# A hybrid encoder trunk on one core: the first mixer's gate projections and output products dealt between retention's steps

## The chip, the cores and the metric

One core of a Trainium2 chip runs the whole kernel in one launch. The metric is the device time in microseconds, the median of several runs. Engines are named as the profile does: PE is TensorE, DVE is VectorE, ACT is ScalarE, POOL is GpSimd, SP is SyncE.

## The reference, cut to what matters

All arithmetic is fp32. There are 256 prompt tokens and 32 sample tokens, two layers, a model width of 1024. Layer 0 (below) has mLSTM and retention heads behind one input and one output projection, layer 1 a gated DeltaNet; each layer ends in a mixture of 32 experts with 4 groups, two experts a token.

```python
def ab_mixer(h, pos, w_in, gate_bias, w_out, norm_a, norm_b, c0, n0, m0, s0):
    qa, ka, va, oa, ia, fa, qb, kb, vb, gb = split_cols(h @ w_in, AB_SPLITS)
    ...
    ya, c1, n1, m1 = mlstm_scan(qa, ka, va, ig, lf, c0, n0, m0)
    ya = rmsnorm(ya, norm_a) * sigmoid(oa)
    qb = rotary(qb, pos); kb = rotary(kb, pos) * DK_B ** -0.5
    yb, s1 = retention_scan(qb, kb, vb, s0)
    yb = rmsnorm(yb, norm_b) * silu(gb)
    return concatenate([ya, yb], -1) @ w_out, c1, n1, m1, s1

def step(s, inp):                      # retention, one block of tokens
    att = einsum('bhtd,bhsd->bhts', qc, kc) * dmat
    o = einsum('bhts,bhse->bhte', att, vc) + q_dec * einsum('bhtd,bhde->bhte', qc, s)
    s = c_dec * s + einsum('bhsd,bhse->bhde', kc * k_dec, vc)
    return s, o

x = x + ab_mixer(rmsnorm(x), ...)
x = x + hier_moe(rmsnorm(x))           # top-1 group, top-2 experts in it: silu(x Wg) * (x Wu) @ Wd
```

## The kernel before, in words

The tokens lie in three tiles: 0 and 1 with 128 prompt tokens, 2 with the 32 sample tokens. Tiles 0 and 1 share one running state, tile 2 has its own. Each engine has its own program, written out in order by hand; events (semaphores) join them. TensorE's two lanes, `L0` (emptied by VectorE) and `L1` (emptied by ScalarE), have two banks each: opening a bank waits until all but the last one of that lane are emptied. A `background` lane takes gate projections, banks 6 and 7 the output products.

The first mixer's input weights come in eight pieces of 512 columns through four slots of `W`. Pieces 2 to 7 are projected with the tokens on the output's partitions (`project_tokens`): 8 steps of 128 rows, two instructions of 512 columns each for tiles 0 and 1, 64 of 32-column weights for tile 2. The mLSTM loop runs over the three tiles, with pieces 4 to 7 laid beside it (`BESIDE`). The last mLSTM tile ends with tile 0's part of piece 7, retention's gates.

Then a second loop runs retention, tile by tile: VectorE rotates the tile's queries and keys (`rotate`, 12 instructions), TensorE transposes them, VectorE and ScalarE copy them out, TensorE multiplies scores, VectorE multiplies the decay in, TensorE transposes the result, ScalarE copies it, TensorE multiplies by the values and updates the state (`half`). The norm of each head (`head_norm`) needs squares from ScalarE and a root from GpSimd, then the SiLU gates; the scaled result is transposed (`finish_half`). In tile 0 the rest of piece 7 (tiles 2 and 1) lies between. In tiles 1 and 2 the output products of the tile before (`output_part`, 8 steps, both column halves in each) lie half ahead of the tile and half behind it. Tile 1's sum, the sample tile's output (`output_sample`), the transposes of X for the router and the logits of the three tiles follow.

SyncE's queue issues 2 MB weight matrices in a fixed order, each behind the event that frees its slot. `FIRST_SLOT` gives the places of the first twelve expert matrices: experts 0 to 3, each with gate, up and down. Slot 6 is `TM`, where tile 0's tokens lie; slot 7 lies over tile 2's tokens; slot 5 is the scratch of retention; slots 0 and 1 hold the output weights. Before, the order was

```python
sp.wait_ge(*piece_done[10 * l + 7])
first(0, 1)
first(0, 2)                          # layer 0
sp.wait_ge(*scratch_free[l])         # tile 2's result transposed
first(1, 0)
sp.wait_ge(*piece_done[10 * l + 8])  # both: the sample tile's output done
first(1, 1)
sp.wait_ge(*piece_done[10 * l + 9])
first(1, 2); first(2, 0); first(2, 1)
sp.wait_ge(states_out, l + 1)
sp.wait_ge(ss_ready.sem, 6 * l + 6)
first(2, 2)
sp.wait_ge(m["gate_used"], 3)        # first expert's gate products done
first(3, 0)
```

and after that a ring: each matrix is loaded when the expert before it in its slot is used. A layer loads 96 matrices.

Of the kernel before, what the change touches and what calls it, by code (L numbers as in the profile page):

```python
# [15 lines left out]
ALU = mybir.AluOpType  # L16
# [3 lines left out]
P = 128  # L20
# [117 lines left out]
def trunk(nc, a):  # L138

    with ExitStack() as ctx:  # L140
# [48 lines left out]
        early_half = heads4(ws[:, 2048:2560])  # L189
        state1 = hs[:, 0:1024].rearrange("p (h n) -> p h n", n=P)  # L190
# [65 lines left out]
        def small(w):  # L256
# [48 lines left out]
        names = ["z_ready", "tm_dve", "tm_act", "exp_in", "exp_out", "lf_ready", "diag_ready", "gm_ready",  # L305
# [5 lines left out]
                 "hn_out", "tail_rows_clear", "router_w", "blank", "masked", "conv_used", "out_ready", "small_ready", "rows_diag", "rows_wide", "hss_act", "y_done", "gates_ready", "out_taken", "inv_ready"]  # L311
# [29 lines left out]
        def _(pe):  # L341
# [116 lines left out]
            def output_part(t, k):  # L458

                if k == 0:  # L460
                    y_transposed()
                    if t:
                        E["out_taken"].wait(pe)
                    elif not side.filled:
                        for p in range(2):
                            piece_in[p].wait(pe, 16)
                    side.emptied(pe)
                n, c = N_TOK[t], COL[t]
                for p in range(2):
                    w = W[:, p, :].rearrange("p (k n) -> p k n", k=KT)  # L470
                    last = mm(banks[6 + p][:n, :], zT[:, k, c:c + n], w[:, k, :], k == 0, k == KT - 1)
                if k == KT - 1:
                    E["out_ready"].mark(last)
# [11 lines left out]

            def to_tokens(t, groups):
                n, c = N_TOK[t], COL[t]
                for g in groups:
                    lane = lanes[g % 2]
                    bank = lane.open(pe)  # L490
                    for j in range(4):
                        last = flip(bank[:n, j * P:j * P + P], zT[:, 4 * g + j, c:c + n], P)
                    lane.close(last)
                E["tm_dve"].wait(pe)
                E["tm_act"].wait(pe)
# [162 lines left out]
            def layer_ab():  # L658
# [10 lines left out]
                for t in range(TILES):  # L669
# [15 lines left out]
                    project_tokens(beside[3])  # L685
                    finish_half(t, 0)

                E["z_ready"].wait(pe)
                for t in range(TILES):
                    n, c = N_TOK[t], COL[t]  # L690
                    if t:
                        for k in range(4):
                            output_part(t - 1, k)
                    E["rot_ready"].wait(pe)
                    for g, base in ((0, 0), (1, 4)):
                        bank = lanes[g].open(pe)
                        for h in range(4):
                            last = flip(bank[:, h * P:h * P + n], rot(base + h)[:n], n)
                        lanes[g].close(last)
                    E["qkT_dve"].wait(pe)  # L700
                    E["qkT_act"].wait(pe)
                    half(t, 1, lambda h: ab_q[:, h, :n], lambda h: ab_k[:, h, :n], 16)
                    if t:
                        for k in range(4, 8):
                            output_part(t - 1, k)
                    else:
                        project_tokens([(7, 2, _ALL), (7, 1, _ALL)])
                        E["z_ready"].wait(pe)
                    finish_half(t, 1)
                scratch_free.append((L1.full.sem, L1.full.made))  # L710
                flip_x(0)
                y_transposed()
                output_sample()
                for p in range(2):
                    piece_done.append((L0.full.sem, L0.full.made))
# [2161 lines left out]
```

## Time and profile before

| | us |
|---|---|
| three runs | 1446.86, 1448.92, 1461.91 |
| median | 1448.92 |
| profiled execution, first to last instruction | 1456.3 |
| mean granted clock of TensorE in it | 0.887 of full |
| TensorE busy | 1144.0 (79%) |
| VectorE, ScalarE, GpSimd busy | 471.0, 251.4, 65.4 |
| HBM traffic over the span | 311 GB/s |

The profiled execution has no time of its own in the list of runs; its span lies 7.4 us above their median. In the profile, "busy" is the time that instructions of an engine cover; `PEclk` and "clock" are the granted share of TensorE's 2.4 GHz; the DMA share is the mean over 16 engines. Nearly all matrix products stand under one line, L343, the transposes under L346, most of VectorE's under L1607: they are helpers, so tiles and times tell the steps apart.

### The profile page before, as it was taken

What the parts mean: (1) busy time and instruction counts of PE and PEld (TensorE: products, weight loads), DVE (VectorE), ACT (ScalarE), POOL (GpSimd) and SP (SyncE); (2) the same over time, 40 slices, a digit from 0 to 9 for tenths busy, and PEclk for the clock granted to TensorE, in tenths of its full rate; (3) what the DMA queues carried; (4) which work ended last, traced back from release to release, by engine and by line L of the source; (5) the groups of instructions that cost most, each with busy time, mean ns of one, the idle gap of its engine ahead of it and who ended that gap; (6) DMA issues with size and microseconds to landing.
All of it is one profiled execution on the core that took longest, in us unless ns stands there. A gap on an engine that the chain in (4) does not pass through costs nothing.

```text
span 1456.3 us, 27754 instructions
## 1 busy us (share of the span) xinstructions
PE 1144.0 (79%) x11710; PEld 723.3 (50%) x11710; DVE 471.0 (32%) x1210; ACT 251.4 (17%) x636; POOL 65.4 (4%) x100
## 2 busy tenths in 40 slices
PE   8999889966685775776799989799767666768674
PEld 6645546643353443443478766556434434434342
DVE  1024345532231221322344646535413213212123
ACT  2123214110110010101232423222101101010101
POOL 2001101010000000000100001010000000000001
PEclk9999899988887987988899999999979879888788
DMA  9752234999999999999933302238999999999995
GB/s 283 170 100 90 99 123 153 425 411 427 428 430 428 429 428 429 428 429 428 354 122 118 118 3 103 89 140 349 424 427 423 428 430 427 431 426 431 426 431 232
DMA packets 54146, 453.87 MB, mean 312 GB/s; under 512 B 5680, under 2 KB 6480, under 8 KB 29760
## 3 DMA queue, kind: packets, MB, share of 16 engines
q1 hardware_dynamic: 52176, 448.35, 76.4%
q0 software_dynamic: 1904, 4.58, 1.2%
q8 instruction: 49, 0.80, 0.2%
q14 instruction: 17, 0.14, 0.0%
HBM read 449.55 MB, written 3.35 MB: 311 GB/s over the span
## 4 chain that ended last, share of the span: by engine, by line
PE 49%; DMA 42%; DVE 4%; issue 3%; ACT 1%; SPq 1%; POOL 0%; DVEq 0%; ACTq 0%; POOLq 0%
PE bank L343 48%; DMA W<-in_moe_w_up 41%; PE bank L346 2%; SPq L2586 1%; DMA X<-in_x_prompt 0%; DVE W L1607 0%; DVE HN L1607 0%; DVE gain L1607 0%; DVE HT L1607 0%; DVE W L1627 0%; DVE HN L1627 0%; POOL sm L2681 0%; DVE zT L2428 0%; ACT TM L1470 0%; DVE gain L1619 0%
## 5 line engine op out<-in xcount | busy, mean ns | idle before, releaser
L343 PE MATMUL bank<-W,zT 128*32 128x256 f32 (+1 forms) x6272 | 503.4, 450 | 245.2 <-DMA W<-in_moe_w_up 211.5
L343 PEld LDWEIGHTS bank<-W,zT 128*32 128x32 f32 (+1 forms) x6272 | 258.4, 127 | 448.6 <-issue 340.7
L2423 DVE TENSOR_TENSOR zT<-zT,bank 64x256 f32<-64x256 f32 x64 | 27.1, 423 | 482.1 <-ACT zT L1562 481.9
L343 PE MATMUL bank<-W,HT 128*32 128x128 f32 (+1 forms) x768 | 135.1, 397 | 2.5 <-ACT TM L1302 2.3
L343 PE MATMUL bank<-HT,W 128*128 128x288 f32 x512 | 126.9, 408 | 0.0
L1562 ACT ACTIVATE zT<-bank 64x256 f32<-64x256 f32 x64 | 24.1, 377 | 496.7 <-PE bank L343 496.7
L343 PEld LDWEIGHTS bank<-HT,W 128*128 128x128 f32 x512 | 96.4, 190 | 26.7 <-DMA W<-in_ab_w_in 0.5
L343 PEld LDWEIGHTS bank<-zT,HN 128*128 128x128 f32 (+1 forms) x832 | 98.4, 194 | 9.8 <-issue 8.5
L343 PE MATMUL bank<-zT,HN 128*128 128x128 f32 (+1 forms) x832 | 101.3, 281 | 1.2 <-DVE HN L1607 0.9
L343 PEld LDWEIGHTS bank<-W,HT 128*32 128x32 f32 (+1 forms) x768 | 62.1, 142 | 58.5 <-issue 54.5
L343 PE MATMUL bank<-zT,HT 128*32 128x256 f32 (+1 forms) x256 | 73.9, 537 | 16.4 <-DVE zT L2433 16.4
L2433 DVE COPY zT<-bank 32x256 f32<-32x256 f32 x128 | 53.3, 416 | 89.7 <-PE bank L343 87.2
L1570 ACT COPY zT<-bank 32x256 f32<-32x256 f32 x128 | 46.6, 364 | 151.1 <-PE bank L343 149.5
L343 PEld LDWEIGHTS bank<-zT,HT 128*32 128x32 f32 (+1 forms) x256 | 27.9, 159 | 59.3 <-issue 59.3
L343 PEld LDWEIGHTS bank<-const,zT 64*128 64x128 f32 (+2 forms) x340 | 37.2, 172 | 28.2 <-issue 27.0
L343 PE MATMUL bank<-const,zT 64*128 64x64 f32 (+3 forms) x340 | 47.6, 289 | 0.4 <-DVE zT L2221 0.4
L1556 ACT ACTIVATE zT<-bank,gcol 128x128 f32<-128x128 f32 x64 | 18.3, 368 | 162.4 <-PE bank L343 162.4
L2458 DVE TENSOR_TENSOR X<-X,bank 128x512 f32<-128x512 f32 x64 | 41.0, 685 | 4.1 <-PE bank L343 3.7
L2680 POOL TENSOR_SCALAR sm<-sm 128x1 f32<-128x1 f32 (+3 forms) x21 | 5.4, 258 | 685.7 <-ACT zT L1234 466.4
L343 PE MATMUL bank<-W 32*32 32x32 f32 (+3 forms) x1352 | 27.9, 199 | 10.4 <-issue 5.0
L343 PEld LDWEIGHTS bank<-W 32*32 32x32 f32 (+3 forms) x1352 | 23.9, 111 | 20.6 <-issue 10.4
L2452 DVE TENSOR_TENSOR X<-X,bank 32x256 f32<-32x256 f32 x64 | 26.5, 415 | 15.6 <-PE bank L343 14.1
(283 smaller groups left out, 854.1 us busy)
## 6 DMA issues: line engine op xcount, KB each, us to landing
W<-in_moe_w_gate SPq DMA_DIRECT2D x62, 2048.0 KB, 17.8
W<-in_moe_w_up SPq DMA_DIRECT2D x62, 2048.0 KB, 22.3
W<-in_moe_w_down SPq DMA_DIRECT2D x62, 2048.0 KB, 20.9
W<-in_ab_w_in SPq DMA_DIRECT2D x8, 2048.0 KB, 16.3
W<-in_c_w_in SPq DMA_DIRECT2D x8, 2048.0 KB, 10.9
W<-in_ab_w_out SPq DMA_DIRECT2D x2, 2048.0 KB, 7.7
TM<-in_moe_w_gate SPq DMA_DIRECT2D x2, 2048.0 KB, 16.7
zT<-in_moe_w_up SPq DMA_DIRECT2D x2, 2048.0 KB, 15.8
```

Source lines behind the costliest of these rows:

```text
L343: return nc.tensor.matmul(out, lhsT, rhs, start=start, stop=stop)
L346: return nc.tensor.transpose(out, src, ident[:n, :n])
L1556: nc.scalar.activation(xg[:, k, :], banks[1][:, (k - 4) * P:(k - 3) * P], ACT.Copy, scale=gcol[:, 4 + l, k:k + 1]).then_inc(m["xg_act"] if ...
L1562: nc.scalar.activation(sg[u % 2], banks[2 + u % 2][0:64, 0:2 * P], ACT.Silu).then_inc(m["silu"], 1)
L1570: ins = nc.scalar.copy(ys[BLK * u:BLK * u + BLK, 256 * c:256 * c + 256], banks[5 + u % 2][BLK * c:BLK * c + BLK, 0:256])
L2423: v.tensor_tensor(hid[u % 2], sg[u % 2], banks[2 + u % 2][64:128, 0:2 * P], ALU.mult).then_inc(m["hidden"], 1)
L2433: ins = v.tensor_copy(ys[BLK * u:BLK * u + BLK, 256 * c:256 * c + 256], banks[5 + u % 2][BLK * c:BLK * c + BLK, 0:256])
L2452: ins = v.tensor_tensor(x, x, banks[4][32 * q:32 * q + 32, 0:256], ALU.add)
L2458: v.tensor_tensor(x, x, banks[(5, 6, 7, 4)[i]][:, :], ALU.add).then_inc(m["added"], 1)
L2586: sp.dma_start(slots[k], flat).then_inc(moe[l]["w_in"][k], 16)
L2680: do(nc.gpsimd.tensor_scalar(src, src, scale, EPS, ALU.mult, ALU.add))
```

## The change

In the first mixer alone, and in the routing behind it:

- TensorE's order is written out: piece 7 of all tiles and the output products of tile 0 are dealt in small groups between the steps of retention, instead of lying ahead of, between and behind the tiles. The transposes of the last mLSTM tile's result move behind tile 0's retention products.
- The rotations of tiles 1 and 2 are made early, tile 2's into `gain`. VectorE takes tile 0's queries ahead of the last mLSTM tile's norm.
- Tile 1's output is computed by column halves, in banks 4 and 5, most of it after the last retention tile, with the sample tile's output and the first router logits in between; it is added by halves.
- The transposes of X and the logits of tiles 0 and 2 move ahead of tile 1's sum; before, all three tiles followed it.
- SyncE loads into `TM` (slot 6) as soon as tile 0's result is scaled, and into slot 7 right behind slot 5.
- GpSimd takes the norms of tiles 0 and 2 around its wait for the stored states.

```diff
@@ TensorE, layer_ab
-                    project_tokens(beside[3])
-                    finish_half(t, 0)
+                    if t < 2:
+                        project_tokens(beside[3])
+                        finish_half(t, 0)
                 E["z_ready"].wait(pe)
-                for t in range(TILES):
...
+                rotated_flips(0)
+                project_tokens([(7, 0, (0, 1))])
+                retention_scores(0)
+                project_tokens([(7, 0, (2, 3))])
+                retention_turn(0)
+                project_tokens([(7, 0, (4,))])
+                retention_values(0)
+                project_tokens([(7, 0, (5, 6, 7))])
+                finish_half(2, 0)
+                project_tokens([(7, 2, _ALL)])
+                finish_half(0, 1)
+                project_tokens([(7, 1, range(6))])
+                rotated_flips(1)
+                project_tokens([(7, 1, (6, 7))])
+                retention_scores(1)
+                output_step(0)
+                retention_turn(1)
+                output_step(1)
+                retention_values(1)
+                for k in range(2, 5):
+                    output_step(k)
+                finish_half(1, 1)
+                rotated_flips(2)
+                output_step(5)
+                retention_scores(2)
+                output_step(6)
+                retention_turn(2)
+                output_step(7)
+                retention_values(2)
+                background.emptied(pe)
+                E["yT_act"].wait(pe)
+                output_columns(1, 0, range(4), 4)
+                finish_half(2, 1)
                 scratch_free.append((L1.full.sem, L1.full.made))
+                E["out_taken"].wait(pe)
                 flip_x(0)
-                y_transposed()
+                E["out_ready"].mark(output_columns(1, 0, range(4, 8), 4))
+                E["yT_act"].wait(pe)
                 output_sample()
-                for p in range(2):
-                    piece_done.append((L0.full.sem, L0.full.made))
+                piece_done.append((L0.full.sem, L0.full.made))
+                output_columns(1, 1, range(4), 4)
+                flip_x(2)
+                E["router_w"].wait(pe)
+                router_logits(0)
+                router_logits(2)
+                E["out_ready"].mark(output_columns(1, 1, range(4, 8), 4))
+                piece_done.append((E["out_ready"].sem, E["out_ready"].made))
...
+            def output_columns(t, p, ks, first):
+                w = W[:, p, :].rearrange("p (k n) -> p k n", k=KT)
+                for k in ks:
+                    last = mm(banks[first + p][:, :], zT[:, k, COL[t]:COL[t] + P], w[:, k, :], k == 0, k == KT - 1)
+                return last
...
@@ ScalarE, layer_ab
+                keys_T(0)
+                scores_T(P)
+                y_squares(P, 1, GAM[0])
+                take_tokens([(7, 0, _ALL)])
+                E["ret_gates"].mark(act.nop())
+                y_T(2, 0)
+                take_tokens([(7, 2, _ALL)])
+                y_T(0, 1)
+                keys_T(1)
+                take_tokens([(7, 1, _ALL)])
+                E["ret_gates"].mark(act.nop())
+                scores_T(P)
...
+                x_ready.wait(act)
+                squares(0)
+                y_T(2, 1)
+                take_x(0)
+                x_ready.wait(act)
+                squares(2)
@@ VectorE, layer_ab
+                    if t == 2:
+                        queries_T(0)
                     head_norm(t, (0,), (4, 20), 0, src=tok[t])
                     signal(E["tile_done"])
                 E["z_ready"].wait(dve)
...
+                retention(0, lambda: rotate(2, GAM[1], (0,)))
+                rotate(1, GAM[1], (0,))
+                E["ret_gates"].wait(dve)
+                head_norm(0, (1,), (4, 20), 1, src=tok[0])
+                signal(E["tile_done"])
+                rotate(1, GAM[1], (1,))
+                signal(E["rot_ready"])
+                rotate(2, GAM[1], (1,))
+                signal(E["rot_ready"])
+                queries_T(1)
+                retention(1)
+                signal(E["state_done"])
+                E["ret_gates"].wait(dve)
+                head_norm(1, (1,), (4, 20), 1, src=tok[1])
+                signal(E["tile_done"])
+                queries_T(2)
+                retention(2)
+                signal(E["state_done"])
+                add_output(0)
+                head_norm(2, (1,), (4, 20), 1, src=tok[2])
+                signal(E["tile_done"])
+                take_x(0)
+                add_columns(0)
+                add_output_sample()
+                take_x(2)
+                clear_logits()
+                take_logits(0)
+                take_logits(2)
+                add_columns(1)
+                signal(x_ready)
@@ SyncE, experts
                     first(0, 2)
+                    sp.wait_ge(E["tile_done"].sem, 4)
+                    first(2, 0)
                 sp.wait_ge(*scratch_free[l])
...
                 first(1, 0)
+                if not l:
+                    first(2, 1)
@@ GpSimd
+            norm_tile(0)
             pool.wait_ge(out_written.sem, 16 * 8)
             nc.gpsimd.sem_inc(states_out, 1)
+            norm_tile(2)
             for l in range(2):
-                for t in (1,) if l else range(TILES):
-                    norm_tile(t)
+                norm_tile(1)
```

The new helpers `rotated_flips`, `retention_scores`, `retention_turn` and `retention_values` hold the steps of the old loop and of `half`, unchanged; `output_step(k)` is `output_part(0, k)`; VectorE's `retention` is its old `half` without the mLSTM parts, and `add_columns(p)` adds one half of tile 1's output.

## Rows read from the trace of the kernel before

**Rows 1.** The page's slices: busy tenths of DMA, 40 slices of the span.

```profile
DMA  9752234999999999999933302238999999999995
```

**Rows 2.** Stretches: us; busy us (instructions) of PE, PEld, DVE, ACT, POOL; PEclk; DMA share; GB/s.

```profile
157.90:239.70 81.80, 71.55 (x303) 40.01 (x303) 32.18 (x76) 12.80 (x48) 8.83 (x13) 0.85 0.18 69
239.70:250.60 10.90, 10.90 (x140) 8.95 (x141) 5.53 (x14) 10.21 (x12) 4.35 (x9) 1.00 0.89 320
250.60:269.60 19.00, 17.06 (x170) 14.36 (x172) 11.71 (x53) 5.42 (x11) 0.71 (x1) 0.91 1.00 423
274.80:694.30 419.50, 291.34 (x3382) 174.83 (x3374) 105.97 (x250) 40.79 (x117) 4.03 (x6) 0.84 1.01 427
```

**Rows 3.** Time line of SyncE's issues: start us, us, engine, line, out and in.

```profile
239.69 0.33 SPq L2586 DMA_DIRECT2D W<-in_moe_w_gate  x1
...
249.37 0.46 SPq L2583 DMA_DIRECT2D conv_sb<-in_moe_w_down  x1
269.56 0.33 SPq L2586 DMA_DIRECT2D W<-in_moe_w_gate  x1
269.94 0.43 SPq L2586 DMA_DIRECT2D W<-in_moe_w_up  x1
276.15 0.33 SPq L2586 DMA_DIRECT2D W<-in_moe_w_down  x1
277.49 0.35 SPq L2586 DMA_DIRECT2D W<-in_moe_w_gate  x1
```

**Rows 4.** Issues at 141.58, 249.37, 269.56 and 269.94 us: KB, us to landing.

```profile
W<-in_ab_w_out SPq DMA_DIRECT2D x1, 2048.0 KB, 7.8
...
conv_sb<-in_moe_w_down SPq DMA_DIRECT2D x1, 128.0 KB, 25.4
...
W<-in_moe_w_gate SPq DMA_DIRECT2D x1, 2048.0 KB, 10.1
W<-in_moe_w_up SPq DMA_DIRECT2D x1, 2048.0 KB, 14.6
```

**Rows 5.** Stretches by granted clock, columns as in the group of stretches above.

```profile
31.00:157.90 126.90, 122.67 (x745) 73.49 (x743) 33.76 (x102) 30.23 (x87) 6.01 (x8) 1.00 0.56 138
158.95:162.36 3.41, 3.41 (x6) 1.37 (x5) 2.13 (x7) 0.06 (x1) 2.87 (x5) 0.51 0.23 84
172.60:179.40 6.80, 6.08 (x56) 5.33 (x58) 1.81 (x3) 1.87 (x9) 1.01 (x2) 0.50 0.00 0
189.70:196.40 6.70, 6.03 (x11) 2.97 (x12) 5.61 (x14) 0.59 (x1) 0.00 (x0) 0.50 0.98 421
227.20:233.90 6.70, 6.70 (x19) 3.97 (x17) 4.10 (x11) 1.28 (x8) 2.03 (x3) 0.50 0.03 10
```

**Rows 6.** Time line of TensorE around tile 1's retention; in brackets idleness before, and releaser.

```profile
190.37 1.09 PE L346 MATMUL bank<-const,W 128*128 128x128 f32 x4 [2.88 <-issue]
...
202.50 1.13 PE L343 MATMUL bank<-W 128*128 128x128 f32 x8 [0.77 <-DVEq L1622]
...
205.86 2.25 PE L343 MATMUL bank<-zT,HN 128*128 128x128 f32 x16
207.94 7.03 PE L343 MATMUL bank<-W,zT 128*128 128x512 f32 x16
```

**Rows 7.** Time line of ScalarE and VectorE in the retention stage.

```profile
167.68 1.28 ACT L1355 ACT_TABLE_LOAD   x1 [0.17 <-ACT zT L1312]
168.97 0.60 ACT L1355 ACTIVATE TM<-bank 128x512 f32<-128x512 f32 x1
...
191.83 0.89 DVE L1607 TENSOR_TENSOR W<-zT,const 128x256 f32<-128x256 f32 x2
...
209.41 0.69 DVE L1607 TENSOR_TENSOR zT<-zT,hgain 128x512 f32<-128x512 f32 x1
...
211.08 1.14 DVE L1627 SCALAR_TENSOR_TENSOR W<-W,sm,zT 128x128 f32<-128x128 f32 x4 [0.98 <-POOL sm L2681]
...
215.01 1.41 DVE L1607 TENSOR_TENSOR X<-X,bank 128x512 f32<-128x512 f32 x2 [2.79 <-PE bank L343]
```

More of the change, by code:

```diff
@@ L189, in trunk @@
         early_half = heads4(ws[:, 2048:2560])
+        rotated = [ab_rot, ab_rot, [heads4(gain[:, 512 * i:512 * i + 512]) for i in range(2)]]
         state1 = hs[:, 0:1024].rearrange("p (h n) -> p h n", n=P)
@@ L484, in output_sample @@
                 lane.close(last)
[L486 to L495, printed above, removed]
             def to_tokens_c(t, groups):
@@ new lines, in layer_ab, with rotated_flips @@
+                E["out_ready"].mark(output_columns(1, 1, range(4, 8), 4))
+                piece_done.append((E["out_ready"].sem, E["out_ready"].made))
+            def rotated_flips(t):
+                n = N_TOK[t]
+                E["rot_ready"].wait(pe)
+                for g in range(2):
+                    bank = lanes[g].open(pe)
+                    for h in range(4):
+                        last = flip(bank[:, h * P:h * P + n], rotated[t][g][:n, h, :], n)
+                    lanes[g].close(last)
@@ new lines, in retention_scores, with retention_turn @@
+            def retention_scores(t):
+                n = N_TOK[t]
+                E["qkT_dve"].wait(pe)
+                E["qkT_act"].wait(pe)
+                bank = L0.open(pe)
+                for h in range(4):
+                    last = mm(bank[:n, h * P:h * P + n], ab_q[:, h, :n], ab_k[:, h, :n])
+                L0.close(last)
+            def retention_turn(t):
+                n = N_TOK[t]
+                E["s_ready"].wait(pe)
+                bank = L1.open(pe)
+                for h in range(4):
+                    last = flip(bank[:n, h * P:h * P + n], Sm[:n, h, :n], n)
+                L1.close(last)
+                if t:
+                    bank = L0.open(pe)
+                    for h in range(4):
+                        last = mm(bank[:n, h * P:h * P + P], ab_q[:, h, :n], states[t][:, 4 + h, :])
+                    L0.close(last)
@@ new lines, in retention_values @@
+            def retention_values(t):
+                n = N_TOK[t]
+                E["st_ready"].wait(pe)
+                bank = L0.open(pe)
+                for h in range(4):
+                    last = mm(bank[:n, h * P:h * P + P], ST[:n, h, :n], tok[t][:n, 16 + h, :])
+                L0.close(last)
+                E["kw_ready"].wait(pe)
+                bank = L0.open(pe)
+                for h in range(4):
+                    last = mm(bank[:, h * P:h * P + P], kw[:n, h, :], tok[t][:n, 16 + h, :])
+                L0.close(last)
@@ L1698, in gates @@
                 return g3
-            def to_tokens(t, groups):
-                n = N_TOK[t]
-                for g in groups:
-                    bank = L0.take(dve)
-                    cp(TM[:n, 4 * g:4 * g + 4, :], heads4(bank[:n, :]), L0.taken)
-                signal(E["tm_dve"])
-                E["tm_act"].wait(dve)
             def diag(col, n):
@@ L2610, in experts @@
                 first(1, 2)
-                first(2, 0)
-                if not l:
-                    first(2, 1)
+                if l:
+                    first(2, 0)
                 sp.wait_ge(states_out, l + 1)
```

161 lines of the change are left out of this document (65 added, 96 removed).

## Prediction

> **What bounds the kernel now.** I read three views in this order. First the slices of the span [rows 1]: the DMA line stands at 9 in both expert stages and at 2 to 4 from slice 4 to slice 7, so the first mixer and the routing behind it (0 to 270 us) are not bound by loads, while the experts are. Second the stretches of the part that the diff rewrites [rows 2]. From 157.9 us, where the last mLSTM tile has issued its products, to 239.7 us, where the output of the last retention tile is transposed, TensorE is busy 71.55 of 81.80 us and DMA 0.18 of the time. From 274.8 to 694.3 us the loads run at 427 GB/s without a break. So an engine chain comes first and a load stream after it, and the question is only when the stream can start and whether it then stays unbroken.
>
> Third, SyncE's own list [rows 3] says what starts it. The loads after the first three leave from 239.69 us on; the tail of the ninth matrix is issued at 249.37 us and takes 25.4 us to land [rows 4], so DMA has work until 249.37 + 25.4 = 274.8 us. The next two matrices wait for the first expert's gate products and are issued at 269.56 and 269.94 us, 5.2 us before DMA would run dry. Therefore the loads, counted from 239.69 us, now set the end of the first expert stage, and the routing chain comes a close second.
>
> Inside the mixer stretch, 81.80 - 71.55 = 10.25 us is idle TensorE. A second loss hides in the busy time: four stretches there show a granted clock of 0.50 or 0.51, which is 1.2 of 2.4 GHz [rows 5]. TensorE is busy 3.41 + 6.08 + 6.03 + 6.70 = 22.2 us in them, so half of that, 11.1 us, is what the lower level costs. The rest, up to 250.6 us where the last router logits are taken, is 71.55 + 10.90 - 11.1 = 71.3 us of work at full clock.
>
> **The change part by part.** No product is added or removed; the 71.3 us stay. What changes is what fills the waits. Prices: 16 products of 512 columns 7.03 us, so 0.44 each (four, a step of one tile's output in both column halves, 1.76); 8 score products 1.13, after 0.77 us of idleness; 16 value products 2.25 [rows 6].
>
> I walked TensorE's new order from 157.9 us with these prices and those of the evacuations behind it [rows 7]. The step between two groups of retention products is an evacuation of 0.60 or 0.69 us on ScalarE or VectorE with its signals, so 0.7 us or more of idleness each time now. In the new order 2 to 12 gate or output products, 0.9 to 5.3 us, stand in each of these places and cover it. These waits remain:
>
> - At the start, the bank for the rotated queries waits for VectorE's state update of the tile before, which I put at 1.0 us, and the first stretch at the low level comes again, since nothing that TensorE does before it changes: 3.41 / 2 = 1.7 us.
> - Tile 0's output transposes wait for the SiLU of tile 0's gates. The piece ends at 172.7 us; ScalarE then needs the table load 1.28 and the SiLU 0.60, VectorE the gain product 0.69 and the scaling 1.14, so 176.8 us with signals: 0 to 4.1 us, of which I take 1.7, since tile 2's transposes and 64 small gate products lie between. VectorE's new wait for this gate holds back the rest of tile 1's rotations (12 instructions of 0.45, half of them ahead of the wait); they end at 179.5 us, and TensorE asks for them at 182.6.
> - Tile 2's output transposes wait for VectorE, where adding tile 0's output (1.41 us) now stands ahead of the scaling: 1.1 us.
> - After tile 1's last output half, 0.7 us for its add and signals plus the transposes' evacuation, 0.9 + 0.9 us.
>
> The sum is 1.0 + 1.7 + 1.7 + 1.1 + 1.8 = 7.3 us against 10.25 + 11.1 = 21.3 us now. The last logits are taken 14.0 us earlier, at 236.6 us. From there to the next loads the chain of choice, gather and first gate product is unchanged and takes 269.56 - 250.60 = 19.0 us [rows 2, 3]: 255.6 us.
>
> The moved rotations cost nothing: 24 VectorE instructions either way, in time in which VectorE is idle (32.18 us busy of 81.80). ScalarE's wait for tile 0's sum, put ahead of tile 2's transposed output, ends at 212 us, before that output exists (214). SyncE's new wait for tile 0's scaling, with all later loads queued behind it, is over (177 us) before SyncE reaches it (185.5 us, tile 1's gates). GpSimd takes the roots for tiles 0 and 2 earlier, behind the state stores, its only other work there (8.83 us busy in the whole stretch).
>
> **TM given up early** moves one matrix to about 185 us, and the scratch comes free at 214 instead of 239.69 us. Six matrices that now queue up at 239.69 are then loaded by about 245 us. This alone is worth nothing, as the next two wait for the gate products at 255.6 us; but it takes the loads off the bound. DMA then starts from rest. A 2 MB load from rest took 7.8 us, against 14.6 - 10.1 + 0.4 = 4.9 us per matrix in the stream [rows 3, 4]; the difference, 2.9 us, is the cost of the start. The stream of the same matrices begins at 255.6 + 2.9 = 258.5 instead of 274.8 us: **16.3 us earlier**. Behind it, SyncE's releases follow at 0.4, 6.6 and 7.9 us [rows 3]; two matrices last 9.8 us, so the third comes 3 us before DMA would be empty. After this the stages are the same.
>
> The Trainium skill, in DMA: Bandwidth & Descriptors (section on the anatomy of one DMA), gives the GpSimd path's fixed cost as 2.0 us with 436 GB/s behind it, so an estimate of 6.8 us for 2 MB. The lone load here took 7.8; by the page's figure the sum would be 0.9 us better.
>
> The profiled execution is 1456.3 us from first to last instruction; the three runs have a median of 1448.92 us. The terms are differences inside one execution, so I take them off the median: 1448.9 - 16.3 = **1432.6 us**.
>
> **Bounds of the unknown costs.** The granted clock in the new order isn't shown by any row. At best it never falls and every wait is covered: 7.3 us more, 1425.3 us. At worst the three later falls return, (6.08 + 6.03 + 6.70) / 2 = 9.4 us: 1442.0 us. I take one fall, because the fall at 189.7 us came with 2.88 us of idleness, which the new order lacks [rows 6], and because from 31.0 to 157.9 us, with 122.67 of 126.90 us busy, the clock was 1.00 throughout [rows 5].
>
> **The rivals.**
>
> 1. The clock still falls. Transposes, 32-row products and short pieces take turns in the new order too, and the fall from 227.2 us shows TensorE busy for all of its 6.70 us [rows 5]. Price 9.4 us, time 1442.0 us; with two falls 1439.
> 2. Nothing is gained. If the three falls return and the pieces are badly placed, so that the waits double (another 7.3 us), 16.3 - 9.4 - 7.3 = -0.4: 1449.3 us. Against it: the pieces are longer than the gaps. The Trainium skill, in Perfetto Trace Analysis (Identifying the Most-Contended Engine), says to work on the engine with the most occupancy, for DMA by its memory traffic. By that rule a change that moves the same bytes leaves the time at 1448.9 us. The rows speak against it in this stretch alone: DMA share 0.18.
> 3. Slower: the clock stays at 1.2 GHz through the mixed order. Each us of work then costs one more; all 71.3 us instead of 3.4 us gives some 68 us, 1432.6 + 68 = 1501 us. It turns the gain into a loss from 16.3 us of full-clock work done at the low level. For it: the falls already cover 22.2 of 71.55 busy us. Against it: each of them ended by itself within 3.41 to 6.80 us, and the full clock of the 126.90 us before.
>
> **How the numbers follow.** Forecast (gain 12 to 20 us, 1429 to 1437) 0.66; better than that 0.03; rival 1 0.18; rival 2 0.08; rival 3 0.05. A measurement of this kernel can tell about 1% (14.5 us) from no change. The forecast's centre is just beyond it: I put 0.51 of its 0.66 on over 1%, with the 0.03 above. Faster 0.54, within 1% 0.41 (0.15 + 0.18 + 0.08), slower 0.05. The range takes in the bounds of the clock, 1425 to 1443 us.
>
> **What would show it.** Right: the issue of the fourth expert's gate matrix at 254 to 258 us, DMA at rest for some 10 us before it, the full stream from then on; TensorE idle under 6 us between 157.9 us and the last logits; one stretch at 0.5 near 160 us. The step on loads is wrong if DMA is never at rest between 214 us and that issue. The step on waits is wrong if TensorE waits over 2 us in one place, most likely at tile 0's or tile 2's output transposes. The clock step is wrong if more than two stretches show 0.5.

## The result, and the profile after

| | before | changed |
|---|---|---|
| median, us | 1451.96 (12 runs, 1446.86 to 1461.91) | 1444.53 (12 runs, 1439.25 to 1450.36) |
| profiled execution: time; span; mean clock | 1458.3; 1456.3; 0.887 | 1443.4; 1441.4; 0.895 |

The ratio is 0.9944, 95% interval 0.9925 to 0.9963: 8.1 us faster, half of the forecast 16.3, and 1444.53 lies just outside the range. A run's time is its span and some 2.0 us in every execution of the two kernels listed, so the execution before, of which only the span was known, took 1458.3 us.

Yet the two profiled executions differ by 14.9 us, and the walk is found again in the trace. The DMA slices of the changed kernel:

```profile
DMA  9852256999999999999833303158999999999995
```

Against [rows 1] the DMA line stands at 5 and 6 in slices 6 and 7 in place of 3 and 4. The stretches, columns as in [rows 2]:

```profile
157.90:235.50 77.60, 72.35 (x440) 43.03 (x441) 36.87 (x86) 23.03 (x54) 13.40 (x21) 0.98 0.50 196
235.50:252.90 17.40, 15.34 (x166) 12.74 (x168) 11.71 (x54) 4.49 (x11) 0.95 (x1) 1.00 0.43 160
244.80:252.90 8.10, 8.10 (x104) 5.94 (x106) 5.74 (x26) 2.43 (x6) 0.00 (x0) 1.00 0.01 2
157.90:161.40 3.50, 3.17 (x10) 2.44 (x11) 2.37 (x7) 0.87 (x3) 2.74 (x5) 0.52 0.24 94
161.40:235.50 74.10, 69.18 (x431) 40.59 (x430) 34.50 (x80) 22.16 (x51) 10.66 (x17) 1.00 0.52 201
```

From 157.9 us to the last logits at 235.5 us (236.6 was forecast; 250.6 before) TensorE is idle for 77.60 - 72.35 = 5.25 us, of a forecast 5.6. One stretch, the fourth row, runs at 0.52, and the rest, the fifth row, at 1.00. DMA is at rest for 8.1 us ahead of the fourth expert's gate load (third row: 0.01). SyncE's issues, columns as in [rows 3]:

```profile
184.39 0.43 SPq L2693 DMA_DIRECT2D TM<-in_moe_w_gate  x1
211.92 0.33 SPq L2693 DMA_DIRECT2D W<-in_moe_w_gate  x1
...
234.35 0.59 SPq L2690 DMA_DIRECT2D conv_sb<-in_moe_w_down  x1
252.89 0.33 SPq L2693 DMA_DIRECT2D W<-in_moe_w_gate  x1
253.26 0.88 SPq L2693 DMA_DIRECT2D W<-in_moe_w_up  x1
259.54 0.33 SPq L2693 DMA_DIRECT2D W<-in_moe_w_down  x1
```

The gate load leaves at 252.89 us, where [rows 3] has 269.56 and the forecast 255.6. Landings of the loads issued at 234.35, 252.89 and 253.26 us, columns as in [rows 4]:

```profile
conv_sb<-in_moe_w_down SPq DMA_DIRECT2D x1, 128.0 KB, 10.4
...
W<-in_moe_w_gate SPq DMA_DIRECT2D x1, 2048.0 KB, 7.9
W<-in_moe_w_up SPq DMA_DIRECT2D x1, 2048.0 KB, 12.4
```

It takes 7.9 us from rest, as the lone load of [rows 4] did (7.8), and lands at 260.8 us, 18.9 us earlier than before (269.56 + 10.1 = 279.7). The waits that the forecast priced are on TensorE's time line:

```profile
158.23 1.94 PE L347 MATMUL bank<-const,W 128*128 128x128 f32 x8 [1.02 <-DVE state L1702]
...
175.10 0.66 PE L347 MATMUL bank<-const,W 128*128 128x128 f32 x4 [1.86 <-DVEq L1697]
175.59 5.32 PE L344 MATMUL bank<-W,HT 128*128 128x512 f32 x12
...
211.46 0.43 PE L347 MATMUL bank<-const,W 32*128 32x32 f32 x4 [1.29 <-DVEq L1697]
...
231.26 1.09 PE L347 MATMUL bank<-const,X 128*128 128x128 f32 x8 [0.91 <-DVEq L1697]
...
233.21 1.95 PE L344 MATMUL bank<-small_w,HT 128*128 128x36 f32 x16 [0.86 <-DVEq L1697]
...
242.43 2.94 PE L344 MATMUL bank<-zT,HN 128*128 128x128 f32 x24 [0.18 <-DVE zT L2487]
```

The brackets read 1.02, 1.86, 1.29 and 0.91 + 0.86 = 1.77 us against the forecast's 1.0, 1.7, 1.1 and 1.8 (0.69 us of the first lie ahead of 157.9 us, so the sum fits the 5.25). The last row concerns the chain behind the logits, forecast at 19.0 us and measured at 252.89 - 235.5 = 17.4: the same 24 products of the gather took longer before, in this row of the trace of before:

```profile
257.46 4.57 PE L343 MATMUL bank<-zT,HN 128*128 128x128 f32 x24 [0.17 <-DVE zT L2380]
```

4.57 - 2.94 = 1.63 us more, as they met a fifth stretch at half clock, which the forecast had left in the chain. So the walk through the new order was good to about 3 us. What failed, above all, is what it was compared with.

### The profile page after: what moved, and what is told of

It reads as the page before. It is cut to its first block, busy times and chain, and to the rows that moved or that the text cites. A ratio compares the mean times of both kernels' runs of the same rounds, so it can differ in the third digit from the quotient of the medians.

```text
span 1441.4 us, 27752 instructions
## 1 busy us (share of the span) xinstructions
PE 1132.6 (79%) x11710; PEld 715.2 (50%) x11710; DVE 471.1 (33%) x1210; ACT 251.7 (17%) x636; POOL 64.4 (4%) x100
## 2 busy tenths in 40 slices
DMA packets 54147, 453.87 MB, mean 315 GB/s; under 512 B 5681, under 2 KB 6481, under 8 KB 29761
## 4 chain that ended last, share of the span: by engine, by line
PE 48%; DMA 42%; DVE 4%; issue 2%; ACT 1%; SPq 1%; POOL 1%; DVEq 0%; ACTq 0%; POOLq 0%
PE bank L344 46%; DMA W<-in_moe_w_up 42%; PE bank L347 2%; SPq L2693 1%; DVE W L1682 0%; DVE W L1702 0%; DMA X<-in_x_prompt 0%; DVE gain L1682 0%; DVE HT L1682 0%; DVE HN L1702 0%; POOL sm L2791 0%; DVE zT L2535 0%; ACT TM L1550 0%; DVE gain L1694 0%; POOL conv_sb L2781 0%
## 5 line engine op out<-in xcount | busy, mean ns | idle before, releaser
L344 PE MATMUL bank<-W,zT 128*32 128x256 f32 (+1 forms) x6272 | 497.9, 447 | 246.9 <-DMA W<-in_moe_w_up 212.4
L344 PEld LDWEIGHTS bank<-W,zT 128*32 128x32 f32 (+1 forms) x6272 | 254.1, 126 | 445.9 <-issue 336.9
L344 PE MATMUL bank<-zT,HN 128*128 128x128 f32 (+1 forms) x832 | 97.8, 276 | 1.2 <-DVE HN L1682 0.9
L344 PE MATMUL bank<-zT,HT 128*32 128x256 f32 (+1 forms) x256 | 74.1, 538 | 16.5 <-DVE zT L2540 16.5
L344 PEld LDWEIGHTS bank<-W 32*32 32x32 f32 (+3 forms) x1352 | 24.7, 115 | 17.4 <-issue 8.5
## 6 DMA issues: line engine op xcount, KB each, us to landing
TM<-in_moe_w_gate SPq DMA_DIRECT2D x2, 2048.0 KB, 15.9
```

The costliest lines, as they stand in the source:

```text
L344: return nc.tensor.matmul(out, lhsT, rhs, start=start, stop=stop)
```

## The experiments

Theory A: dealing the products into retention's waits carries the gain, by less idleness and less low clock; the forecast was too large because its execution of before held an unusual amount of low clock. Rivals: B, the gain in the first layer is full but given back in the second; C, the rest of the change (column halves, early rotations, TM) carries it; D, the load stream has slack behind its start; E, the low clock is chance in both orders alike; F, the second layer's small loads cost nothing in the stream.

One measure runs through all traces: the time from the first expert load (151 to 154 us; it stands ahead of the changed part) to the issue of the fourth expert's gate load, called the distance below. "Low clock" is the length of stretches at 0.5 between the two (one that begins in this time counts whole). All worked out from the issues, landings and clock of each profiled execution, in us:

| kernel | time of this execution | low clock | first expert load to fourth gate load | that gate matrix landed | last load of layer 0 landed |
|---|---|---|---|---|---|
| before (of the forecast) | 1458.3 | 27.2 | 116.8 | 279.7 | 704.1 |
| before, again | 1454.0 | 17.0 | 110.4 | 275.6 | 701.2 |
| before, third | 1453.3 | 17.0 | 110.2 | 275.4 | 700.3 |
| before, fourth | 1456.0 | 20.4 | 114.0 | 276.1 | 701.9 |
| before, waits filled with unread products | 1451.1 | 6.8 | 106.9 | 270.2 | 695.7 |
| changed, products in blocks | 1450.3 | 23.9 | 112.4 | 272.0 | 698.1 |
| changed | 1443.4 | 3.4 | 100.9 | 260.8 | 687.2 |
| changed, again | 1443.8 | 3.4 | 100.8 | 260.8 | 689.0 |
| changed, third | 1444.0 | 3.4 | 100.9 | 260.7 | 688.3 |
| changed, late TM | 1446.4 | 13.6 | 102.9 | 262.8 | 688.8 |
| changed, late stream | 1448.1 | 13.6 | 109.6 | 269.1 | 694.1 |
| changed, states later | 1435.7 | 3.4 | 100.9 | 259.8 | 684.8 |
| before, cut behind the first layer | 717.2 | 17.0 | 110.9 | 274.6 | 697.7 |
| changed, cut behind the first layer | 707.2 | 13.6 | 102.9 | 263.4 | 687.1 |

**Both kernels again**, unchanged.

> The kernel before, unchanged, profiled once more. Theory A (the profiled execution of before was an unlucky one: its retention stretch lost more to the lower clock and to waits than most executions do): the fourth expert's gate matrix is issued 5 to 9 us earlier than the 269.6 us of the first profile, at 260 to 265 us, with fewer or shorter stretches at clock 0.5 between 158 and 240 us. Theory B (the mixer's gain is there in every execution and the rest of the program gives half of it back): the issue stands at 269 to 270 us again, and the four stretches with it. Against the kernel before both say 1.000.

> The changed kernel, unchanged, profiled once more. Both theories: the fourth expert's gate matrix at 252 to 255 us, since its TensorE hardly waits there; ratio to before near 0.994. Theory A: the distance to the same issue in the new profile of before is 7 to 11 us. Theory B: 16 to 17 us again, and the gain shrinks to 6 to 9 us by the end of the span.

Measured: before 1452.26 us (12 runs; ratio 0.9984, 0.9965 to 1.0003, so the same as itself); changed 1443.81 us (8 runs; 0.9937, 0.9913 to 0.996). The 8 to 9 us stand. The mixer of before, by stretches (columns as above):

```profile
158.40:165.20 6.80, 6.80 (x16) 3.97 (x15) 3.95 (x13) 1.28 (x8) 3.16 (x5) 0.50 0.52 194
175.40:182.20 6.80, 6.08 (x48) 5.36 (x52) 2.05 (x3) 1.86 (x9) 0.64 (x2) 0.50 0.00 0
182.20:236.40 54.20, 47.62 (x225) 25.73 (x217) 25.50 (x60) 7.09 (x27) 5.43 (x7) 1.00 0.23 88
```

From 182.2 to 236.4 us the clock is 1.00. The stretches at 189.7 and 227.2 us of [rows 5], 6.03 + 6.70 us of busy TensorE and so 6.4 of the 11.1 us, are not there (the first one is 6.80 us long in place of 3.41), and the gate load comes 110.4 us behind the first expert load, not 116.8. The change found less to win in this execution: the two new gate loads lie 11.3 us apart (264.70 and 253.38 us), where A had 7 to 11 and B 16 to 17. The third execution of before, profiled to see whether the distance of the gate load goes with the low clock, had 17.0 and 110.2 us, as A expected.

**Both kernels cut behind the first layer.**

```diff
             layer_ab()
             experts(0)
-            layer_c()
-            experts(1)
```

> The kernel before, cut behind the first layer: it leaves out the second mixer and the second expert stage, and its final norm is taken of the first layer's result. Some 725 us. Theory A: its median is 7 to 9 us above that of the changed kernel cut in the same way. Theory B: 15 to 17 us above it.

> The changed kernel, cut behind the first layer: it leaves out the second mixer and the second expert stage, and its final norm is taken of the first layer's result. Theory A: 7 to 9 us under the kernel before cut in the same way. Theory B: 15 to 17 us under it.

Measured: 715.31 us (5 runs, 711.65 to 717.18) and 703.09 us (5 runs, 701.5 to 709.42). The copies leave out the second layer and its loads. The first layer ends 12.2 us earlier, some 4 us more than what the whole kernel shows and 4 less than forecast, between what A and B expected. So about half of the miss is there before the second layer, and rival B gets at most the other half; five runs each, spread over 5.5 and 7.9 us, don't split it more finely.

**The waits of the old order filled** with 2 to 10 products of 128 columns that nothing reads.

```diff
                     E["rot_ready"].wait(pe)
                     ...
                         lanes[g].close(last)
+                    meanwhile((6, 3, 2)[t], background)
                     E["qkT_dve"].wait(pe)
...
                 project_tokens(beside)
+                meanwhile(fill, background)
                 E["s_ready"].wait(pe)
```

> The kernel before, with 2 to 10 products of 128 columns that nothing reads put into each of TensorE's waits in retention. It computes the same; the order of everything else stays. Theory A (what differs between executions of before, and most of what the change gains, is the lower clock behind these waits): at most one stretch at clock 0.5 between 158 and 240 us is left, and from the first expert load to the fourth gate load it takes 103 to 107 us, against 110 to 117 in the three profiles of before and 101 to 103 in those of the changed kernel; the median is 4 to 7 us under before. Theory B (the waits themselves count, the clock does not): 110 us or more, median within 2 us of before.

Measured: 1449.02 us (12 runs), ratio 0.9979 (0.9962 to 0.9995), 3.1 us faster. Its stretches:

```profile
158.70:162.10 3.40, 3.40 (x5) 1.35 (x4) 1.94 (x6) 0.00 (x0) 3.02 (x5) 0.50 0.21 69
162.10:230.60 68.50, 66.61 (x373) 41.58 (x372) 28.97 (x65) 11.71 (x40) 6.17 (x9) 1.00 0.19 72
```

Filled, the clock stays at 1.00 from 162.1 to 230.6 us. In the table, 27.2, 20.4, 17.0 and 6.8 us of low clock go with 116.8, 114.0, 110.2 to 110.4 and 106.9 us: 20.4 us less of it gives 9.9 us, about half. That is the clock's price in this order on the whole, sized without the change; step by step it is uneven, as 3.4 us more (17.0 to 20.4) go with 3.6 to 3.8 us. The median gains less than the 4 to 7 us that A expected, and less than half of the change's 8 us. So the low clock alone is not most of the gain, unless the unread products cost time themselves, which no run shows. The mean clock of its 12 runs is 0.8951, that of the 23 of before beside them 0.8925.

**The products in blocks**: the changed kernel, with the gate and output products behind each tile's retention steps instead of between them.

```diff
                 rotated_flips(0)
-                project_tokens([(7, 0, (0, 1))])
                 retention_scores(0)
-                project_tokens([(7, 0, (2, 3))])
                 retention_turn(0)
-                project_tokens([(7, 0, (4,))])
                 retention_values(0)
-                project_tokens([(7, 0, (5, 6, 7))])
+                project_tokens([(7, 0, _ALL)])
```

(tiles 1 and 2 likewise).

> The changed kernel with the gate projections and tile 0's output products in blocks behind each tile's retention steps instead of between them. The rotations, the order of the tail and the early load stay. Theory A (the dealing is what gains: it covers 6 to 7 us of waits and keeps the clock up): the waits and two or three stretches at 0.5 return, and from the first expert load to the fourth gate load it takes 108 to 114 us; the median is back within 3 us of before. Theory C (the early rotations and the reordered tail carry the gain): 101 to 104 us, median as the changed kernel's.

Measured: 1453.39 us (10 runs), ratio 1.0009 (0.9992 to 1.0025): the whole gain is gone, though early rotations, column halves and early TM are all in it. Rival C falls. Its waits and its clock:

```profile
160.48 2.05 PE L344 MATMUL bank<-W 128*128 128x128 f32 x8 [0.83 <-DVEq L1690]
163.45 1.12 PE L347 MATMUL bank<-const,HN 128*128 128x128 f32 x4 [0.92 <-DVEq L1690]
165.28 3.78 PE L344 MATMUL bank<-TM,HN 128*128 128x128 f32 x16 [0.72 <-ACTq L1387]
```

```profile
157.40:171.00 13.60, 10.82 (x39) 8.65 (x40) 9.33 (x22) 2.72 (x12) 4.46 (x7) 0.50 0.13 44
171.00:208.50 37.50, 33.00 (x202) 19.24 (x201) 16.19 (x39) 7.98 (x22) 2.56 (x4) 1.00 0.44 176
208.50:215.30 6.80, 6.80 (x19) 4.00 (x18) 2.25 (x6) 1.28 (x8) 2.03 (x3) 0.50 0.07 20
```

Three waits of 0.72 to 0.92 us return around tile 0's retention, and there the clock stays at 0.50 for 13.6 us, against 3.4 to 6.8 us with the products dealt between. The Trainium skill, in TensorE: Matmul & The Clock Gate (A second HAM failure mode: psum-queue depth-cycling), describes a clock that swings between its levels because TensorE pauses briefly between groups of products. The first two stretches agree: 0.50 where 13.6 us hold 10.82 us of work, then 1.00. So does the fill above, which takes such pauses away and keeps the order. The third stretch is at 0.50 with TensorE busy throughout, behind pauses of 0.60 and 0.43 us, so a pause inside the stretch isn't needed.

**TM late**: TM and slot 7 loaded at their old places in SyncE's order.

```diff
                     first(0, 2)
-                    sp.wait_ge(E["tile_done"].sem, 4)
-                    first(2, 0)
...
                 first(1, 0)
-                if not l:
-                    first(2, 1)
...
                 first(1, 2)
-                if l:
-                    first(2, 0)
+                first(2, 0)
+                if not l:
+                    first(2, 1)
```

> The changed kernel with the two loads into the token buffers (TM and slot 7) at their old places in SyncE's order, behind the output weights' slots. The prediction's step (given up early it is worth nothing, since DMA rests before the fourth gate load): the nine first matrices are landed by 245 to 256 us, before or just as the stream starts, and the stream and the median stay within 1.5 us of the changed kernel's. Rival: the early load is what takes the loads off the bound, and without it the first loads of the stream land 3 to 6 us later.

Measured: 1440.82 us (4 runs), ratio 0.9921 (0.9891 to 0.995), not worse than the changed kernel. SyncE:

```profile
231.84 0.43 SPq L2693 DMA_DIRECT2D TM<-in_moe_w_gate  x1
...
255.07 0.33 SPq L2693 DMA_DIRECT2D W<-in_moe_w_gate  x1
```

The matrix goes into TM 47 us later, and the tail of the ninth matrix lands at 255.1 us, 10.3 us later than in the changed kernel (244.8), just as the gate products give their slot free. The gate matrix lands 2.0 us later (262.8), but this execution also had 13.6 us of low clock, and the medians show no loss. So far as four runs tell, the forecast's "worth nothing alone" holds. The scratch that comes free at 212 instead of 239.69 us, by the new order of TensorE (213.01 us here), is what takes the loads off the bound.

**The stream started late**: in layer 0 the fourth expert's gate load waits for the first expert's down products.

```diff
-                sp.wait_ge(m["gate_used"], 3)
+                sp.wait_ge(m["gate_used"] if l else m["down_used"], 3)
                 first(3, 0)
```

> The changed kernel, in whose first layer the fourth expert's gate load (and the two loads behind it) waits for the first expert's down products instead of its gate products: in the two profiled executions of the changed kernel these end 6.7 and 6.5 us later (259.5 and 260.0 against 252.9 and 253.4 us). Theory A (from the start of the stream on, the first expert stage is set by the loads, so that what the change gave at the stream's start goes to the end one for one): the fourth expert's gate matrix lands 6.5 us later, at some 267 us, the last load of layer 0's experts too, and the median is 5 to 7 us over that of the changed kernel run beside it, at the old kernel's or 1 to 3 us under. Rival D (the stream has slack behind its start, so that a later start is caught up in part, and this is where part of the forecast gain of 16.3 us went): the median rises by 3 us or less, and the last load of layer 0's experts comes less than 4 us later.

> The changed kernel again, as the partner of the run with the late start, and a third profiled execution of it. Theory A (in this order the low clock in the mixer stays at one or two stretches): 3.4 to 6.8 us of low clock between 150 and 240 us, the fourth expert's gate load issued 100 to 103 us after the first expert load, median ratio 0.992 to 0.996. Rival E (the low clock of an execution is chance in both orders alike): 13 us or more of low clock in the mixer in this execution too, and the load 106 us or more behind the first expert load.

> The kernel before again, one more profiled execution of it, to see which of its executions the forecast was made from. Theory A: about 13.6 us of low clock in the mixer, as in two others of its executions, and the fourth expert's gate load issued 110 us after the first expert load; the 23.9 us and 116.8 us of the execution that the forecast rests on are the exception. Rival E: 20 us or more of low clock and 114 us or more again, so that the execution of the forecast is as common as the others and its terms stand.

Measured: 1449.33 us (12 runs; 0.9989, 0.9969 to 1.0009) beside 1440.93 us for the changed kernel itself (12 runs; 0.9942, 0.9922 to 0.9961): 8.4 us by the medians, 6.8 by the ratios. In the trace

```profile
260.78 0.33 SPq L2693 DMA_DIRECT2D W<-in_moe_w_gate  x1
261.15 0.43 SPq L2693 DMA_DIRECT2D W<-in_moe_w_up  x1
261.63 0.43 SPq L2693 DMA_DIRECT2D W<-in_moe_w_down  x1
```

the load leaves 7.5 us later (253.31 in the changed kernel itself), lands 8.4 us later, and the last load of layer 0 comes 5.8 us later. Rival D, with 3 us or less at the end and under 4 at the last load, falls: the start of the stream reaches the end for the most part. Some 2.6 us are caught up inside the stream, and these two executions end only 4.1 us apart.

Of the two other executions, the changed kernel's had 3.4 us of low clock for the third time, as A expected. That of the kernel before had 20.4 us (17.0 of them in the mixer) and 114.0 us. A expected 13.6 us in the mixer and 110 us, E 20 us or more and 114 us or more, so A's picture of one odd execution is too simple: before varies (17.0, 17.0, 20.4, 27.2 us of low clock), and the forecast's execution is the far end of it. Stretches of the fourth execution of before:

```profile
156.00:162.80 6.80, 6.80 (x21) 4.90 (x21) 4.87 (x15) 1.28 (x8) 3.18 (x5) 0.50 0.59 236
...
190.20:193.60 3.40, 3.40 (x5) 1.33 (x4) 3.16 (x8) 0.06 (x1) 0.00 (x0) 0.50 1.02 434
193.60:224.30 30.70, 27.00 (x120) 15.23 (x119) 14.90 (x34) 3.56 (x13) 2.40 (x3) 1.00 0.16 63
224.30:231.10 6.80, 6.80 (x20) 4.31 (x20) 4.25 (x11) 1.27 (x8) 2.03 (x3) 0.50 0.00 0
```

The falls near 190 and 224 us are back here, at the places of [rows 5], while the one at 172.6 us is missing. The new order's executions are not all alike either: with TM late, with the late stream and in the copy cut behind one layer, none of which changes TensorE's order in the mixer, two stretches of 6.8 us stood near 156 and 235 us (13.6). In these rows the first is the changed kernel's second execution, the others are those of late TM:

```profile
161.80:253.40 91.60, 84.63 (x596) 53.26 (x598) 46.42 (x134) 26.64 (x61) 11.80 (x19) 1.00 0.49 193
...
156.70:163.50 6.80, 6.28 (x18) 4.20 (x19) 4.22 (x13) 1.86 (x9) 3.17 (x5) 0.50 0.45 168
235.20:242.00 6.80, 6.80 (x34) 6.80 (x34) 4.00 (x21) 3.43 (x5) 2.23 (x3) 0.50 1.04 440
```

Between 163.5 and 234.4 us the new order had no low clock in any of its seven profiled executions, and the old order had some in each of its five (the copies cut behind the first layer counted). So E falls for this stretch, and in the table the ranges don't meet: 3.4 to 13.6 against 17.0 to 27.2 us. The 10.2 us more of late TM go with only 2.0 us more up to the gate load (102.9 against 100.9), so half is not the price of low clock everywhere.

**The second layer's states loaded later**: two loads of GpSimd, 258 and 512 KB, taken out of the first expert stage.

```diff
                     pool.wait_ge(moe[l]["down_used"], 5)
-                    load(const[...], a["const_sample"], state_in)
-                    load(state2[:, :, :], a["state_gdn"][0, 0]..., state_in)
...
                     norm()
+                    load(const[...], a["const_sample"], state_in)
+                    load(state2[:, :, :], a["state_gdn"][0, 0]..., state_in)
                     router_weights(1)
```

> The changed kernel, in which GpSimd's two larger loads for the second layer (258 and 512 KB, in the changed kernel issued at 276.0 and 276.7 us, inside the first expert stage's load stream) are issued behind that stream, some 700 us after the start, where DMA is partly at rest; TensorE waits for them ahead of the sample tile's decay products. The stream from the landing of the fourth expert's gate matrix to the last of layer 0's experts took 426.4, 428.3 and 427.6 us in three profiled executions of the changed kernel and 423.8 us in its copy cut behind the first layer, which has none of these loads. Theory A (the first stage is load bound from the stream's start, and part of what is lost between the stream's start and its end are these loads): the stream takes 424 to 425.5 us, the end comes 1 to 3 us earlier, and the median ratio is 0.991 to 0.994. Rival F (they cost nothing there, the streams differ by chance): 426 to 428.5 us as before, ratio 0.993 to 0.996. If the second mixer needs them sooner than they land, the second layer's expert stage starts later instead, and the gain is eaten up.

Measured: 1439.1 us (6 runs), ratio 0.9932 (0.991 to 0.9954). GpSimd's issues:

```profile
696.17 0.63 POOL L2782 DMA_DIRECT2D const<-in_const_sample  x1 [0.30 <-POOL sm L2792]
696.80 0.91 POOL L2782 DMA_DIRECT2D state<-in_state_gdn  x1
```

The stream from the gate matrix's landing to the last load takes 425.0 us, against 426.4, 428.3 and 427.6 in the changed kernel: A's size, but from one execution, and the late stream, which kept these loads, took 425.1 too. The kernel before also has them in its stream (issued at 291.87 us), which took 424.4 to 425.8 us, so they can make a difference between the two kernels only by costing more where the changed one has them. Without any of the second layer's loads, in the cut copies, the streams of both take about the same, 423.1 and 423.7 us. The interval covers A's ratios and F's. So it beats the kernel before, 0.9932, and can't be told from the changed kernel, 0.9942.

## Why the prediction was wrong

**What bounds the kernel** was right: engines first, then loads, and the start of the stream sets the end for the most part (late stream: 7.5 us at the start, 5.8 at the last load, 6.8 to 8.4 in the medians).

**The walk** fits the profiled execution of the changed kernel term by term: waits, one stretch at half clock near 160 us, DMA at rest (8.1 us where about 10 were forecast), the start from rest. Its stream began 18.9 us earlier by the landing and ended 704.1 - 687.2 = 16.9 us earlier; 16.3 were forecast. TM early was worth nothing, as said.

**The step that failed** is the last of the sum: "The terms are differences inside one execution, so I take them off the median". One term is no property of the order but of the execution: the 11.1 us of low clock, with 1.6 more hidden in the chain of 19.0 us. Between the first expert load and the fourth gate load that execution had 27.2 us of low clock, three others of the same kernel 17.0, 17.0 and 20.4, so by half their share is worth 3.4 to 5.1 us less. Their loads say the same. The tail of the ninth matrix, issued at 246.60, 245.86 and 246.86 us, took in these three (columns as in [rows 4])

```profile
conv_sb<-in_moe_w_down SPq DMA_DIRECT2D x1, 128.0 KB, 24.1
conv_sb<-in_moe_w_down SPq DMA_DIRECT2D x1, 128.0 KB, 24.6
conv_sb<-in_moe_w_down SPq DMA_DIRECT2D x1, 128.0 KB, 24.4
```

Counted from the first expert load (at 154.31, 154.00 and 152.89 us), DMA would run dry after 274.8 - 152.8 = 122.0 us in the forecast's execution and after 116.4, 116.5 and 118.4 us in the others, 3.6 to 5.6 us sooner. From their rows the 16.3 would have been 10.7 to 12.7 us, which is still 3 to 5 us above the measured gain: the execution explains about half of that miss, and the rest is open (below).

The runs' mean clock over the whole span says how far out the execution was: over 88 other executions of before it ranges from 0.885 to 0.900 with a mean of 0.892, it goes with the time (correlation -0.71), and a line through them gives 0.74 us for each 0.001. The forecast's execution had 0.887; 6% of the 88 lie at or under that. The line puts such an execution at 1455.7 us, 3.8 above the median of 1451.9; it took 1458.3. By the 3.4 to 5.1 us above, the low clock of the mixer is worth about 4 of the 6.3 us by which it lay above its median. Taken off its own time, the sum gives 1458.3 - 16.3 = 1442.0, and the profiled execution after took 1443.4. Taken off the median, it counts the same bad luck as a gain.

In numbers: the difference of the profiled executions, 14.9 us, is 7.4 between the medians, 6.3 by which the one before lies over its median, and 1.1 by which the one after lies under its own (sum 14.8). The forecast time missed by 11.9 us. Of these 3.0 are the base, as the three runs shown had a median of 1448.92 and all twelve 1451.96; the other 8.9 are the gain, 16.3 against 7.4 us.

The Trainium skill says of the ramp to the full clock, in TensorE: Matmul & The Clock Gate (What's actually happening), that the number of products at the low level varies from run to run of the same kernel, and that a model shouldn't be fitted to one count. For the later falls of this case the table shows the same, with 17.0 to 27.2 us in one kernel and 3.4 to 13.6 in one order.

**The rivals.** Rival 1 (the clock falls return, 1442.0) is nearest to the measured time and yet not what happened: none of its three later falls (172.6, 189.7 and 227.2 us) returned in any of the seven executions of the new order. That only one stretch was left, as the forecast took it, is so in four of the seven; in the other three a second one stood near 235 us, where the last logits are taken. A time alone would have confirmed the wrong mechanism. Rival 2 needed the pieces to be badly placed; the kernel in blocks shows that case, at before's time. Equal bytes did not keep the time: both profiled executions moved 453.87 MB. Rival 3 (a clock that stays low) did not occur; the mixed order ran at 1.00 for 74 us.

**What stays open.** The four profiled executions of before lie 1.0 to 6.3 us over the medians beside them, the three of the changed kernel from 1.1 under to 3.1 over; why the profiled ones of before took so long isn't settled. How much of the 8 us is the clock isn't either: over all runs its mean rises only from 0.892 to 0.893, but most low clock lies in the expert stages (0.84 in [rows 2]), where loads set the end. The runs speak for the smaller part: filling the old order's waits raised the mean further, to 0.895, and gained 3.1 us, while the changed kernel's second set of runs was 9 us faster at an equal mean of 0.892. From the stream's start to the end of the kernel some of the gain is lost in the traces: the gate matrix lands 15.9 us earlier on average (four before, three after), the last load of layer 0 13.7, and the end comes 11.7 earlier. About 2 us go in the stream, where the second layer's small loads are a weak candidate, as the kernel before has them too, and 2 in the second layer, which has stretches of low clock of its own (13.6 to 30.6 us, in either kernel). The rest, from 11.7 to some 8 us, is that the profiled executions of before lie above their medians.

## What to carry to other kernels

Before the sum, set the profiled execution beside the runs: where its time is above their median and its mean clock is low, part of the loss to be seen is that execution's own, and a gain counted from it comes off its own time, not off the median. Price idle time from the trace, but low clock from several executions or as a range. Dealing independent products into short waits paid here, in the waits (10.25 us idle before, 5.25 after) and in the clock (no low clock behind 163.5 us in the mixer); the same products in blocks behind the waits paid nothing.

## What the runs showed of the hardware

Over 88 executions one unchanged kernel on one core has a mean granted clock from 0.885 to 0.900 and a time from 1444.4 to 1458.5 us, and the two go together (correlation -0.71). Low clock comes and goes at nearly the same places of the program (near 158, 174, 190 and 226 us) in some executions and not in others. A 2 MB load took 7.4 to 8.3 us after DMA had been at rest for 8 to 16.5 us (the changed kernel, in blocks, late stream), and 7.7 us where the load before it had only just landed (late TM: landed at 255.1, next issue at 255.07). So far as this one execution shows, the cost of the start is that of an empty queue, not of a rest.
